# A hybrid decoder layer on eight cores: the pieces of the mixer's units are issued in another order

**Profiler page.** The page is one execution under the profiler, slowest core; times in us unless marked ns, Lnnn a source line. Parts: engine busy times, 40 slices in busy tenths (PEclk is TensorE's granted clock), DMA queues, the critical chain, the costliest instruction groups (busy, mean ns, idle before and its releaser), DMA issues.

```text
span 1543.2 us, 24945 instructions; the slowest of 8 cores (1540.1 to 1543.5 us)
## 1 busy us (share of the span) xinstructions
PE 1337.8 (87%) x8353; PEld 635.2 (41%) x8353; DVE 624.6 (40%) x1148; ACT 637.4 (41%) x1071; POOL 255.5 (17%) x487
## 2 busy tenths in 40 slices
PE   0389999999999996768787887699999999999990
PEld 0145444444444443333343443244444444444440
DVE  1222221035422026786667777666641035322005
ACT  1431112461121455777777787653223371111221
POOL 3012221112221111111121111011111211111100
PEclk9999999999999997888899999899999999999995
DMA  9947875459995354455565666365985756755323
GB/s 198 210 73 104 124 106 77 61 85 139 146 145 78 56 79 69 63 75 77 74 96 78 95 89 91 51 99 87 190 150 74 107 87 122 131 76 71 58 31 111
DMA packets 97803, 151.66 MB, mean 98 GB/s; under 512 B 10128, under 2 KB 32144, under 8 KB 97680
## 3 DMA queue, kind: packets, MB, share of 16 engines
q0 software_dynamic: 69552, 124.09, 56.0%
q1 hardware_dynamic: 28128, 25.98, 5.6%
HBM read 261.05 MB, written 13.05 MB: 178 GB/s over the span
## 4 chain that ended last, share of the span: by engine, by line
PE 75%; DVE 7%; issue 7%; ACT 7%; DMA 3%; ACTq 0%; DVEq 0%; POOL 0%; POOLq 0%
PE pb L636 20%; PE pb L680 20%; PE pb L647 19%; PE pb L1511 6%; DMA ring<-w_ada 3%; PE pb L470 2%; PE pb L1580 2%; DVE tmp L541 1%; DVE regC L2070 1%; DVE regC L2127 1%; PE pb L1643 1%; PE pb L426 1%; ACT L1870 1%; DVE regC L2171 1%; PE pb L730 1%
## 5 line engine op out<-in xcount | busy, mean ns | idle before, releaser
L636 PE MATMUL pb<-regA,ring 128*128 128x512 bf16 x1408 | 335.0, 381 | 0.4 <-ACT regA L1755 0.4
L647 PE MATMUL pb<-regA,ring 128*128 128x512 bf16 x1408 | 333.8, 380 | 0.0
L680 PE MATMUL pb<-regC,ring 128*128 128x512 bf16 x1408 | 314.1, 379 | 1.2 <-DVE modpart L444 1.2
L948 DVE TENSOR_TENSOR regC<-sg,pb 128x512 bf16<-128x512 f32 x176 | 121.0, 688 | 402.8 <-PE pb L647 369.1
L813 ACT ACTIVATE sg<-pb 128x512 f32<-128x512 f32 x176 | 105.0, 597 | 415.4 <-PE pb L636 412.3
L647 PEld LDWEIGHTS pb<-regA,ring 128*128 128x128 bf16 x1408 | 138.2, 98 | 167.3 <-issue 2.1
L680 PEld LDWEIGHTS pb<-regC,ring 128*128 128x128 bf16 x1408 | 137.2, 98 | 164.9 <-issue 1.2
L636 PEld LDWEIGHTS pb<-regA,ring 128*128 128x128 bf16 x1408 | 130.0, 98 | 145.1 <-issue 4.7
L1511 PE MATMUL pb<-regA,ring 128*128 128x512 bf16 x640 | 173.9, 422 | 8.7 <-ACT regC L1836 4.4
L832 ACT ACTIVATE regB<-pb 128x512 f32<-128x512 f32 x64 | 38.2, 596 | 206.0 <-PE pb L680 205.9
L541 DVE SCALAR_TENSOR_TENSOR tmp<-xT_sb,Acoef,rstd 128x512 f32<-128x512 f32 x64 | 45.8, 749 | 187.3 <-ACT rstd L501 147.8
(11 more groups left out here) (248 smaller groups left out, 1331.5 us busy)
## 6 DMA issues: line engine op xcount, KB each, us to landing
ring<-w_in POOLq DMA_DIRECT2D x96, 256.0 KB, 4.6
ring<-w_gate POOLq DMA_DIRECT2D x88, 256.0 KB, 6.0
ring<-w_up POOLq DMA_DIRECT2D x88, 256.0 KB, 5.5
ring<-w_ada POOLq DMA_DIRECT2D x72, 256.0 KB, 6.2
ring<-w_down POOLq DMA_DIRECT2D x64, 256.0 KB, 5.0
ring<-w_out POOLq DMA_DIRECT2D x40, 256.0 KB, 4.6
xT_sb<-xT SPq DMA_DIRECT2D x4, 2048.0 KB, 46.6
yT<-xT_sb SPq DMA_DIRECT2D x4, 2048.0 KB, 9.1
```

Source lines behind the costliest of these rows:

```text
L636: mm = pe.matmul(pg[:], wg[:, c, :], k.hT[bi][:, c, :], start=(c == 0), stop=(c == 7))
L647: mm = pe.matmul(pu[:], wu[:, c, :], k.hT[bi][:, c, :], start=(c == 0), stop=(c == 7))
L680: mm = pe.matmul(py[:], wd[j // 8][:, j % 8, :], k.actT[bi][:, j, :], start=(j == 0), stop=(j == NJ - 1))
L948: dve.tensor_tensor(k.actT[bi][:, j, :], k.sg[n % 2][:], k.pb[2 + n % 2][:], ALU.mult).then_inc(k.dve_act, 1)
```

**Old kernel.**

- runs of the kernel: 1546.48, 1547.65 and 1713.17 us
- median: 1547.65 us
- the profiled execution: span of its slowest core: 1543.5 us
- the eight cores in it: 1540.1 to 1543.5 us
- granted TensorE clock, mean of the span: 0.953 to 0.958
- busy shares of the span: PE, DVE, ACT, POOL: 87%, 40%, 41%, 17%

**Task.**

```python
proj = h @ w_in                      # 1024 -> 3072: u, y, q, f_raw, v, g, 512 each
# group 1, RG-LRU
uc = causal_conv(u, conv0, w, b)     # 4 taps
r, ig = sigmoid(uc @ w_a + b_a), sigmoid(uc @ w_x + b_x)        # block diagonal
log_a = -8 * r * softplus(-lam); a = exp(log_a)
h_t = a_t * h_(t-1) + sqrt(-expm1(2 * log_a)) * ig * uc
o_lru = h_t * gelu(y)
# group 2, HGRN2: 4 heads of 128, chunks of 64 tokens
f = lb + (1 - lb) * sigmoid(f_raw); k = 1 - f; bc = cumsum(log f) in a chunk
o = (q * exp(bc)) @ S + causal(q k decay) @ v
S = exp(bc_last) * S + (k * exp(bc_last - bc))^T @ v            # from chunk to chunk
o_hg = rms_norm(o) * silu(g)
x += gm * rms_norm([o_lru | o_hg] @ w_out)
```

**Patch.** The four lists are put in another order; every piece stays, with the same operands and buffers. The new loops run from iteration -1 (VectorE from -2, ScalarE from 0) and are shifted by parts of a unit: TensorE issues f and u of unit i + 1 in the second half of iteration i, after the `y` of unit i - 1, and the state products d of unit i are separated from its ktr transposes by y and f. hst, d and wx stand at other places between the large pieces. VectorE puts the four-tap conv directly behind the scan bc and ahead of khT, and does b, h, on and mix of unit i - 1 between khT and the state updates of unit i. GpSimd's list follows TensorE's. Five waits are moved or added because the list no longer implies them. The diff without the lines it takes out (the old loops are printed above; a line "..." stands where they were):

```diff
@@ -1332,6 +1332,10 @@
     return (B, 2 * ((i - 6) % 4)) if i >= 6 and B < 3 else (None, None)
+def has_wout(i):
+    return 6 <= i < 18
 def res_chunks(i):
     if 11 <= i <= 14:
@@ -1368,37 +1372,26 @@
 def gpsimd_prompt(k):
...
+    for i in range(-1, NU + 3):
+        if 0 <= i < NU:
+            gpsimd_in(k, "v", i, 16)
+            gpsimd_in(k, "q", i, 8)
+        if has_wout(i):
+            B, dc = wout_block(i)
+            gpsimd_out(k, B, dc + 1)
+        if 0 <= i - 1 < NU:
+            gpsimd_in(k, "y", i - 1, 4)
+        if 0 <= i + 1 < NU:
+            gpsimd_in(k, "f", i + 1, 12)
+        if 0 <= i < NU:
+            gpsimd_in(k, "g", i, 20)
+        if 0 <= i + 1 < NU:
+            gpsimd_in(k, "u", i + 1, 0)
+        if has_wout(i + 1):
+            B, dc = wout_block(i + 1)
+            gpsimd_out(k, B, dc)
     for dc in range(8):
         gpsimd_out(k, 3, dc)
...
 def gpsimd_in(k, what, n, first):
@@ -1414,48 +1407,49 @@
 def tensor_prompt(k):
...
+    for i in range(-1, NU + 3):
+        if 0 <= i - 1 < NU:
+            tensor_o(k, i - 1)
+        if 0 <= i < NU:
+            tensor_v(k, i)
+        if 0 <= i - 1 < NU:
+            tensor_hst(k, i - 1)
+        if 0 <= i < NU:
+            tensor_q(k, i)
+        if has_wout(i):
+            B, dc = wout_block(i)
+            tensor_wo(k, B, dc + 1, k.P0, (k.m["vtok"], i + 1) if i < NU else (k.m["ys"], 8 * B + dc))
+        if 0 <= i < NU:
+            tensor_wa(k, i)
+            tensor_ktr(k, i)
+        if 0 <= i - 1 < NU:
+            tensor_y(k, i - 1)
+        if has_wout(i):
+            tensor_stw(k, *wout_block(i))
+        if 0 <= i + 1 < NU:
+            tensor_f(k, i + 1)
+            if i + 1 == 0:
+                tensor_down_square(k, 0, 1, 15)
+        if 0 <= i < NU:
+            tensor_d(k, i, 0)
+            tensor_wx(k, i)
+            tensor_g(k, i)
+            tensor_sc(k, i)
+        q, chunks = sqx_chunks(i + 1)
         for c in chunks:
             tensor_stx(k, q, c)
...
+        if 0 <= i < NU:
+            tensor_d(k, i, 1)
+        if has_wout(i):
+            B, dc = wout_block(i)
+            tensor_stw(k, B, dc + 1)
+        if 0 <= i < NU:
+            tensor_oi(k, i)
+        if 0 <= i + 1 < NU:
+            tensor_u(k, i + 1)
+        if has_wout(i + 1):
+            B, dc = wout_block(i + 1)
+            tensor_wo(k, B, dc, k.P1, (k.m["gq"], i + 1) if i + 1 <= NU else (k.m["ge"], NU))
     for dc in range(8):
         free = ((k.m["scT"], NU), (k.m["st"], NST * NU))[dc] if dc < 2 else (k.m["yd"], dc - 1)
@@ -1538,8 +1532,8 @@
     tensor_piece(k, "u", n, k.P0)
...
+def tensor_q(k, n):
+    if has_wout(n):
         B, dc = wout_block(n)
         k.nc.tensor.wait_ge(k.m["ys"], 8 * B + dc + 1)
     elif n:
@@ -1668,59 +1662,58 @@
 def scalar_prompt(k):
...
     scalar_half_end(k, 0, 1)
...
+    for i in range(NU + 3):
+        if 0 <= i - 1 < NU:
+            scalar_thr(k, i - 1)
         if i == 13:
...
+            scalar_ps(k)
+        if 0 <= i - 2 < NU:
+            scalar_ge(k, i - 2)
+        if 0 <= i - 1 < NU:
+            scalar_thi(k, i - 1)
+        if 0 <= i < NU:
+            scalar_thn(k, i)
         q, chunks = sqx_chunks(i)
         for c in chunks:
             scalar_sqx(k, q, c)
...
+        if 0 <= i - 1 < NU:
+            scalar_gth(k, i - 1)
+        if 0 <= i < NU:
+            scalar_lf(k, i)
+        if 0 <= i - 1 < NU:
+            scalar_a(k, i - 1)
+            scalar_Sb(k, i - 1)
+        if 0 <= i < NU:
+            scalar_ub(k, i)
         q, chunks = scale_chunks(i)
         for c in chunks:
             scalar_shift_h(k, q, c)
...
+        if 0 <= i - 1 < NU:
+            scalar_hsq(k, i - 1)
+        if has_wout(i):
+            B, dc = wout_block(i)
+            scalar_y(k, B, dc, k.P1)
+        if 0 <= i < NU:
+            scalar_eP(k, i)
+            scalar_eN(k, i)
+            scalar_vtok(k, i)
+        if i in (10, 14):
+            scalar_post_rstd(k, (i - 10) // 4)
+        if 0 <= i - 1 < NU:
+            scalar_a2(k, i - 1)
+            scalar_rl(k, i - 1)
+        if 0 <= i < NU:
+            scalar_ucb(k, i)
+        if 0 <= i - 1 < NU:
+            scalar_mu(k, i - 1)
+        if has_wout(i):
+            B, dc = wout_block(i)
+            scalar_y(k, B, dc + 1, k.P0)
         if i in (3, 7, 15):
             scalar_pre_rstd(k, (3, 7, 15).index(i))
...
+        if 0 <= i - 1 < NU:
+            scalar_re(k, i - 1)
     scalar_sqx(k, 3, 6)
     scalar_sqx(k, 3, 7)
@@ -1735,6 +1728,15 @@
     scalar_shift_h(k, 3, 7)
+def scalar_ps(k):
+    act, m = k.nc.scalar, k.m
+    act.wait_ge(m["y"], 12)
+    act.wait_ge(k.dve_s1, 6)
+    act.activation(out=k.ps[:], in_=k.bPre[:, 0:24 * NS].rearrange("p (f t) -> p f t", t=NS),
+                   func=AF.Copy).then_inc(m["ps"], 1)
 def scalar_sqx(k, q, c):
     act, m, j = k.nc.scalar, k.m, 8 * q + c
     b = PRE[q][0]
@@ -1968,37 +1970,37 @@
     dve.memset(k.hst, 0.0).then_inc(m["zero"], 1)
     dve.wait_ge(m["zero"], 6)
     vector_ffn_residual(k, 2, range(0, 3))
...
+    for i in range(-2, NU + 3):
         q, chunks = scale_chunks(i)
         for c in chunks:
             vector_scale(k, q, c)
...
+        if 0 <= i < NU:
+            vector_bc(k, i)
+            vector_conv(k, i)
+            vector_khT(k, i)
+            vector_qT(k, i)
+        if 1 <= i + 2 <= 4:
+            vector_ffn_residual(k, 3, range(2 * (i + 2) - 2, 2 * (i + 2)))
+        if 0 <= i - 2 < NU:
+            vector_mixl(k, i - 2)
+        for B, c in res_chunks(i + 1):
+            vector_res(k, B, c, k.tmpR)
+        if 0 <= i - 1 < NU:
+            vector_b(k, i - 1)
+        if 0 <= i < NU:
+            vector_ktok(k, i)
+        if 0 <= i - 1 < NU:
+            vector_h(k, i - 1)
+            vector_on(k, i - 1)
+        if 0 <= i < NU:
+            vector_state(k, i, 0)
+        if 0 <= i - 1 < NU:
+            vector_mix(k, i - 1)
+        if 0 <= i < NU:
+            vector_scT(k, i)
+            vector_gi(k, i)
+            vector_gq(k, i)
+            vector_state(k, i, 1)
         if i == 0:
             vector_ffn_residual(k, 2, range(3, 8))
     for dc in range(8):
@@ -2087,6 +2089,7 @@
 def vector_qT(k, n):
     dve, m, u = k.nc.vector, k.m, k.u
     dve.wait_ge(m["q"], n + 1)
+    dve.wait_ge(m["eP"], n + 1)
     if n:
         dve.wait_ge(m["o"], n)
     dve.tensor_tensor(u.qT[:], k.P1[:], u.eP[:], ALU.mult).then_inc(m["qT"], 1)
@@ -2175,6 +2178,7 @@
 def vector_gi(k, n):
     dve, m, u = k.nc.vector, k.m, k.u
     dve.wait_ge(m["thi"], n + 1)
+    dve.wait_ge(m["conv"], NCONV * n + 5)
     dve.scalar_tensor_tensor(u.thi[:], u.thi[:], 1.0, u.uc[:], ALU.add, ALU.mult).then_inc(m["gi"], 1)
@@ -2207,7 +2211,10 @@
 def vector_mixl(k, n):
     dve, m, u = k.nc.vector, k.m, k.u
     B = n // 4
+    if B >= 2 and n % 4 == 0:
+        dve.wait_ge(m["wo"], 8 * (B - 1))
     dve.wait_ge(m["ge"], n + 1)
+    dve.wait_ge(m["h"], n + 1)
     dve.tensor_tensor(k.mixT[B % 2][:, n % 4, :], u.ge[:], u.bt[:], ALU.mult).then_inc(m["mixl"], 1)
```

More of the change, by code:

```diff
@@ L1538, in tensor_u @@
     tensor_piece(k, "u", n, k.P0)
-def tensor_q(k, n, after_wo):
-    if after_wo:
+def tensor_q(k, n):
+    if has_wout(n):
         B, dc = wout_block(n)
@@ L1670, in scalar_prompt @@
 def scalar_prompt(k):
-    act, m = k.nc.scalar, k.m
     scalar_half_end(k, 0, 1)
-    for i in range(NU + 2):
-        n = i
-        B, dc = wout_block(i)
+    for i in range(NU + 3):
+        if 0 <= i - 1 < NU:
+            scalar_thr(k, i - 1)
         if i == 13:
[L1678 to L1687, removed]
+            scalar_ps(k)
[5 more added lines that the diff above has]
+            scalar_thn(k, i)
         q, chunks = sqx_chunks(i)
@@ L1712, in scalar_prompt @@
             scalar_shift_h(k, q, c)
-        if 0 <= n - 1 < NU:
-            scalar_rl(k, n - 1)
-            scalar_mu(k, n - 1)
+        if 0 <= i - 1 < NU:
[19 more added lines that the diff above has]
+            scalar_y(k, B, dc + 1, k.P0)
         if i in (3, 7, 15):
             scalar_pre_rstd(k, (3, 7, 15).index(i))
[L1718 to L1723, removed]
+        if 0 <= i - 1 < NU:
+            scalar_re(k, i - 1)
     scalar_sqx(k, 3, 6)
```

**After the run.** New time over old: 0.9617, so faster.

The changed kernel is faster. Its executions took 1486.57, 1487.40 and 1487.82 us against 1545.56 to 1547.78 us before: a ratio of 0.9617, 95% interval 0.9601 to 0.9633, 59 us.

A forecast was written before the change was run, and what follows sets the result against it. No engine was taken as the limit in the mixer, but waits round a ring. Three quarters of TensorE's four largest waits (54.4 us), 41 us, off 1547.65 gave about 1507 us, between 1482 and 1538.

The forecast's parts named there:

- What bounds the mixer: Mixer: no single engine is the limit; a unit takes 21.8 us, about 5 us of it waits passed round a ring.
- The length of a unit by hand: Mixer, new lists: about 18.5 us for a unit without w_out, limited by VectorE's chain, and 20 to 21 with it.
- The sum: Mixer: three quarters (41 us) of TensorE's four largest waits, at hst, d, ktr and wa (54.4 us together), would go.
- What it said of the single waits: TensorE in the mixer: waits of hst (16.5 us) and d (15.3) nearly gone, ktr (12.9) and wa (9.7) smaller.
- Why hst and ktr would wait less: TensorE's new list: v between o and hst, and two large pieces more between f and ktr, shorten their waits.
- The clock: Early mixer units: denser matmuls may raise the granted clock from 0.83, giving a little more, with no time stated.
- The way to the other side: VectorE: conv, about 3 us, between bc and khT delays ktr; unhidden, 16 units lose 48 us, ending about 1555 us.

**Why the prediction was right in its direction and too small in size.**

The main cause of the 59 us is that the four lists together make the ring of one unit shorter: 24.2 us a unit before, 20.7 after, 53.0 of the 58.1 us of the profiled spans. Each gap in which an engine waits for another one within a unit now holds work that is ready: on VectorE the conv while ScalarE makes eP and eN, h and on of the unit before while TensorE makes the state products; on TensorE y and f while VectorE copies ktok. Counted on TensorE the gain has two parts: it is idle 38.3 us less, and, with the granted clock at 0.98 and no longer at 0.88 from 600 to 900 us, busy 19.8 us less for the same matmuls. The prediction put the first at 41 us and gave the second no number.

- **What bounds the mixer** (no engine, but waits passed round a ring; 21.8 us in a unit without w_out and without residual additions, against 16.7 us of VectorE's work): right. Neither TensorE nor VectorE nor ScalarE does less work, and the time fell.
- **The length of a unit by hand** (18.5 us without w_out, 20 to 21 with it): near. Two units without w_out and without residual additions took 16.1 and 18.2 us; the three intervals ahead of them, where VectorE also adds residuals, 19.7 to 26.6 us, and the ten intervals with w_out 20.7 us in the mean, against 24.6 before.
- **The sum** (three quarters of TensorE's four largest waits, 41 us, all of them called on the path): the way failed, and that its size came near the idle time saved is partly luck. With the square of the output computed earlier in the old lists, the largest of the four (16.5 us, at hst) went to nothing, the next one behind it, at ktr, grew from 12.9 to 26.4 us, and the time stayed within 0.2%. In the changed kernel the four waits fell from 54.4 to about 28.5 us (hst 5.2, d 10.9, wa 12.4, ktr none), 26 us and not 41; the other 12 of the 38.3 us came from waits that the sum left out. The prediction had a better way at hand: its own unit of 18.5 us against 21.8, 3.3 us in 16 units, makes 53 us. That this is just what the units brought is partly luck too: the units without w_out and residuals gained 4.7 us each, those with w_out 3.9, the first three 1.4.
- **What it said of the single waits** (hst and d nearly gone, ktr and wa smaller): hst fell to 5.2 us, ktr to nothing; d kept 10.9 of 15.3 us, and wa rose from 9.7 to 12.4, 7.2 us of that in one wait.
- **Why hst and ktr would wait less** (v now between o and hst, two more large pieces between f and ktr): misread. In the old list v and q both stood between o and hst already, and between f and ktr both lists have the same four large pieces, g, u, v and q. What frees hst is ScalarE's list, where the square of the output now stands ahead of eP: with it put back behind vtok, hst waited 42.4 us and the kernel took 1511.9 us.
- **The clock** ("a little more"): the term that was mis-sized. It was a third of the gain, 19.8 us of TensorE's busy time. The run with the state products put back directly behind ktr shows the same from the other side: 44 us more idle time on TensorE came with 19 us more busy time for the same matmuls.
- **The way to the other side** (conv ahead of khT delays ktr and costs 48 us): right in kind for the old lists, at half the size, and not true of the new. In the old lists conv moved there alone cost 25 us: the wait of ktr rose by 32 us, as feared, and VectorE had nothing left to do while TensorE makes the state products, which was not seen (that wait went from 9.4 to 49.5 us). In the new lists ktr doesn't wait for khE at all, and conv's place is worth 70 us: with conv alone put back the kernel took 1557.5 us.

What the nine runs show together is that the parts don't add. Undone alone in the changed kernel, conv's place costs 70 us, that of f 73 (two runs), that of the state products 65, that of h and on 31, that of the square about 25 (one run); every one of the first three costs more than the whole change brought. Done alone in the kernel before, conv's place lost 25 us, the y piece ahead of the state products 19, conv with ucb and wa about 20, and the square nothing. The reason is in how a list works: an engine that stands at a piece can't do the ready one behind it. With f put back behind the second half of the state products, ScalarE stood 87.6 us at the tanh of f while the tanh of g behind it had its operand, and VectorE stood 62.8 us for the latter. The Trainium skill's page "PSUM — Partial Sum Buffer", section "Engine vs sequencer instructions", says that the queues of ScalarE and VectorE are strict FIFO and that matmuls start and complete in program order; this trace agrees, with those 87.6 us beside it.

The two levels of the clock can be read from the rows as well. Sixteen matmuls of 512 columns took 3.61 us at a granted clock of 1.00. With the state products put back behind ktr, and behind a wait of 2.57 us, they took 6.08 in a stretch with 0.59. The page "TensorE: Matmul & The Clock Gate" of the Trainium skill, section "Wait — 56ns, not 53.3ns?", gives 215.7 ns from one such matmul to the next at 2.4 GHz and 426.7 ns at 1.2 GHz, an estimate of 3.5 and 6.8 us for sixteen; the first measured value lies near the upper level, the second between the two, nearer the lower one, as its granted clock does.

What stays open: how the gain would divide among smaller sets of the moves. No set that makes the old lists faster was found; conv with ucb and wa, the most likely one, was not it. That h and on as well as f would have to be added to it is suggested by the single undoings, but was not tried in the old lists. The time with the square late rests on one run, that with f late on two.

**What to carry to other kernels.**

When no engine is full, write down the ring of one unit with the pieces between each pair of waits, and compare its length before and after; don't add up a table of waits, as taking one away can only move it. Look in each gap for ready work of a neighbouring unit, on every engine at once: a move that opens a gap elsewhere, without a filler for it, loses. And count with a wait of TensorE the matmuls behind it at the lower clock: here they added about half as much again (19.8 us to 38.3 in the change, 19 to 44 with the state products put back).

**What the runs showed of the hardware.**

The granted clock moves between two values within a unit, 1.00 and about 0.50 (2.4 and 1.2 GHz): with the state products put back behind ktr it was 0.50 from 720 to 724 us on core 0, behind a wait of 2.50 us, and 1.00 again from 726 to 730 us. In three units without w_out of that run, sixteen matmuls behind waits of 5.45, 2.57 and 2.51 us took 5.23, 6.08 and 5.30 us, against 3.61 behind waits of 0.3 us in the changed kernel. The length of a wait alone did not decide it: behind one of 2.41 us (it ended at 814.0 us) the clock stayed at 1.00, and in the changed kernel it fell to 0.51 from 648 to 650 us, behind one of 1.51 us (it ended at 646.3 us). Over 600 to 900 us the mean was 0.98 in the changed kernel, with TensorE busy 257 us, and 0.88 with the state products put back, busy 230 us on core 0; with f put back TensorE was also busy 230 us, and the mean was 0.92.

Cores of one execution differ in it: with the state products early, cores 4 and 5 had a mean granted clock of 0.939 and 0.938 and spans of 1554.7 and 1553.8 us, the six others 0.950 to 0.952 and 1547.7 to 1551.1 us.
